# Expert weights of a mixture-of-experts kernel sent in pairs of slabs

### Which function is being tuned?

```python
def _hier_moe(h, w_rg, b_rg, w_re, b_re, w_gate, w_up, w_down):
    ...   # per token one group of 8 experts, of which the best two; their weights "gate"
    def expert_block(args):
        xb, e = args
        hb = jax.nn.silu(xb @ w_gate[e]) * (xb @ w_up[e])     # 1024 -> 512
        return hb @ w_down[e]                                 # 512 -> 1024
    ...

def first_block(x, ...):
    for i in range(DEPTH):                                    # DEPTH = 2
        ...                                                   # front: attention, convolution, w_out
        h2 = _rms_norm(x, norm_ffn[i])
        x = x + _hier_moe(h2, ...)
        g_ple = jax.nn.sigmoid(_rms_norm(x, norm_ple[i]) @ w_ple_gate[i])
        x = x + g_ple * (p[i] @ w_ple_proj[i])
```

### What was edited?

The expert slabs lie in memory by twos, so that partition p of both slabs is one row of 32 KB. Slabs 12 to 91 of each layer are sent two at a time, 4 MB in one transfer, into two neighbouring slots; the unit that holds `late` (slots 6 and 11) goes as two single transfers, of 16 KB rows. A pair is sent when both slots are free, and both slabs of it wait for the whole pair. The first twelve expert slabs, which fill the slots as the front frees them, are sent singly, and out of order (`sooner`), so that each lies where the cycle of pairs wants it; the last four are sent singly too. The slots of the front's slabs are a fixed turn (`FRONT_RING`) in place of the least recently filled one.

```diff
+FRONT_RING = ((5, (0, 1, 2, 3), 4), (2, (4, 5, 0, 1), 3))
...
+    def add_pair(self, s, at):
+        i = len(self.slot)
+        before = max((self.last[k] for k in (s, s + 1)), key=lambda k: self.at[k])
+        self.count[s] += 1
+        for n in range(2):
+            self.slot.append(s + n)
+            self.before.append(before)
+            self.last[s + n] = i + n
...
+            self.sent.append((s, self.count[s]))
+            self.twin.append(n == 0)
     def expert(self, layer, m):
+        if m < CYCLE:
+            return self.first[layer, "moe"] + self.sooner[layer].index(m)
         return self.first[layer, "moe"] + m + (m >= MOE_SLABS - FC)
...
-        cycle = [s.slot[i] for i in done]
-        cycle = [RING + 3] + cycle[:3] + [RING + 1, RING + 4, cycle[3], RING + 2, RING] + cycle[4:] + [LATE]
...
-        for m in range(MOE_SLABS):
-            if m == MOE_SLABS - FC:
-                s.add((l, "ple"), [cycle[m % CYCLE]], P, 1, PLE // P * (D + T), m0 + MOE_SLABS)
-            s.add((l, "moe"), [cycle[(m + (m >= MOE_SLABS - FC)) % CYCLE]], P, 1, SLAB, m0 + m)
+        units = [(RING, LATE), pairs[0:2], pairs[2:4], (RING + 3, RING + 4), (RING + 1, RING + 2), tuple(sorted((a, b)))]
+        place = [k for unit in units for k in unit]
+        early = [RING + 3, *pairs[0:3], RING + 1, RING + 4, pairs[3], RING + 2, RING, b, a, LATE]
+        s.sooner[l] = [place.index(k) for k in early]
+        for m, k in zip(s.sooner[l], early):
+            s.add((l, "moe"), [k], P, 1, SLAB, m0 + m)
+        single = MOE_SLABS - FC
+        for m in range(CYCLE, single):
+            k = place[m % CYCLE]
+            if LATE in units[m % CYCLE // 2]:
+                s.add((l, "moe"), [k], P, 1, SLAB, m0 + m)
+            elif m % 2 == 0:
+                s.add_pair(k, m0 + m)
+        s.add((l, "ple"), [place[single % CYCLE]], P, 1, PLE // P * (D + T), m0 + MOE_SLABS)
+        for m in range(single, MOE_SLABS):
+            s.add((l, "moe"), [place[(m + 1) % CYCLE]], P, 1, SLAB, m0 + m)
...
-        both = np.concatenate([gu, dn], axis=1).reshape(QUADS * QUAD_SLABS, P, SLAB)
+        both = np.concatenate([gu, dn], axis=1).reshape(MOE_SLABS // 2, 2, P, SLAB).transpose(0, 2, 1, 3).reshape(MOE_SLABS, P, SLAB)
...
+            if m < MOE_SLABS:
+                both = self.twins(layer)[m // 2]
+                if self.slabs.twin[i]:
+                    to = self.ring[:, s:s + 2] if s < RING else self.extra[:, s - RING:s - RING + 2]
+                    sp.dma_start(to.rearrange("p s n -> p (s n)"), both).then_inc(self.landed[s], 16)
+                else:
+                    sp.dma_start(self.slot(s)[:], both[:, m % 2 * SLAB:(m % 2 + 1) * SLAB]).then_inc(self.landed[s], 16)
+                self.issued += 1 + self.slabs.twin[i]
+                continue
...
     def wait(self, pe, i):
-        pe.wait_ge(self.landed[self.slabs.slot[i]], 16 * self.slabs.nth[i])
+        s, n = self.slabs.sent[i]
+        pe.wait_ge(self.landed[s], 16 * n)
         return self.view(i)
```

More of the change, by code:

```diff
@@ L246, in __init__ @@
         self.count = {s: 0 for s in range(CYCLE)}
+        self.sent, self.twin = [], []
         self.first = {}
+        self.sooner = {}
     def add(self, name, slots, rows, chunks, cols, at=None):
@@ L259, in add @@
         self.at.append(i if at is None else at)
+        self.sent.append((s, self.count[s]))
+        self.twin.append(False)
+    def add_pair(self, s, at):
[6 more added lines that the diff above has]
+            self.last[s + n] = i + n
+            self.shape.append((P, 1, SLAB))
+            self.at.append(at + n)
+            self.nth.append(self.count[s])
+            self.sent.append((s, self.count[s]))
+            self.twin.append(n == 0)
     def expert(self, layer, m):
+        if m < CYCLE:
+            return self.first[layer, "moe"] + self.sooner[layer].index(m)
         return self.first[layer, "moe"] + m + (m >= MOE_SLABS - FC)
@@ L277, in plan @@
     for l in range(DEPTH):
[L278 to L284, removed]
+        a, pairs, b = FRONT_RING[l]
+        turn = [a, *pairs, b]
+        names = ["q", "cu", "cg", "k", "v"] + ["gab"] * 4 + ["y_a", "y_b"] + ["w_out"] * 2
+        for n, name in enumerate(names):
+            s.add((l, name), [turn[n % RING]], P, AC if name in ("y_a", "y_b") else DC, D if name in ("y_a", "y_b") else BANK)
         m0 = len(s.slot)
-        done = [s.first[l, "gab"] + 2, s.first[l, "gab"] + 3, s.first[l, "y_a"], s.first[l, "y_b"], m0 - 2, m0 - 1]
-        cycle = [s.slot[i] for i in done]
-        cycle = [RING + 3] + cycle[:3] + [RING + 1, RING + 4, cycle[3], RING + 2, RING] + cycle[4:] + [LATE]
         guard = {RING + 1: s.first[l, "y_a"], RING + 4: s.first[l, "y_a"], RING + 2: s.first[l, "y_b"], RING: s.first[l, "w_out"]}
         s.last.update(guard)
-        for m in range(MOE_SLABS):
-            if m == MOE_SLABS - FC:
-                s.add((l, "ple"), [cycle[m % CYCLE]], P, 1, PLE // P * (D + T), m0 + MOE_SLABS)
-            s.add((l, "moe"), [cycle[(m + (m >= MOE_SLABS - FC)) % CYCLE]], P, 1, SLAB, m0 + m)
+        units = [(RING, LATE), pairs[0:2], pairs[2:4], (RING + 3, RING + 4), (RING + 1, RING + 2), tuple(sorted((a, b)))]
[14 more added lines that the diff above has]
+            s.add((l, "moe"), [place[(m + 1) % CYCLE]], P, 1, SLAB, m0 + m)
         tail = ring if l < DEPTH - 1 else range(3, RING)
@@ L431, in issue @@
                 sp.wait_ge(*self.guard[i])
+            at = self.slabs.at[i]
+            layer = max((l for l in range(DEPTH) if at >= self.slabs.first[l, "moe"]), default=None)
+            m = MOE_SLABS if layer is None else at - self.slabs.first[layer, "moe"]
+            if m < MOE_SLABS:
[7 more added lines that the diff above has]
+                continue
             n = chunks * cols // 2 if i == 0 else 0
@@ L434, in issue, with twins @@
                 sp.dma_start(self.slot(s)[0:rows, 0:n], self.stream[0, 0:rows, 0:n]).then_inc(self.opened, 16)
-            sp.dma_start(self.slot(s)[0:rows, n:chunks * cols], self.stream[self.slabs.at[i], 0:rows, n:chunks * cols]).then_inc(self.landed[s], 16)
+            sp.dma_start(self.slot(s)[0:rows, n:chunks * cols], self.stream[at, 0:rows, n:chunks * cols]).then_inc(self.landed[s], 16)
             self.issued += 1
+    def twins(self, layer):
+        m0 = self.slabs.first[layer, "moe"]
+        return self.stream[m0:m0 + MOE_SLABS].rearrange("(q a) p n -> q (a p n)", a=2).rearrange("q (p n) -> q p n", p=P)
     def wait(self, pe, i):
-        pe.wait_ge(self.landed[self.slabs.slot[i]], 16 * self.slabs.nth[i])
+        s, n = self.slabs.sent[i]
+        pe.wait_ge(self.landed[s], 16 * n)
         return self.view(i)
@@ L1487, in over_block @@
         filled, emptied = self.filled, self.emptied
-        m0 = store.slabs.first[layer, "moe"]
-        slabs = store.stream[m0:m0 + MOE_SLABS].rearrange("(q j) p n -> q j p n", j=QUAD_SLABS)
+        twins = store.twins(layer).rearrange("(q j) p n -> q j p n", j=QUAD_SLABS // 2)
         ident = self.const[:, C_ID:C_ID + P]
@@ L1503, in _ @@
                     for m in range(QUAD):
[L1504 to L1510, removed]
+                        waits = ((filled["down"], q * (4 * QUAD) + (m * 4 + 4)), (self.gate_used, q * QUAD + (m + 1)),
+                                 (filled["gate_up"], q * (4 * QUAD) + (m * 4 + 8)))
+                        for piece, (ready, value) in enumerate(waits):
+                            sp.wait_ge(ready, value)
+                            to = (down_w if piece == 2 else gate_w).rearrange("p (j b) n -> p b j n", b=2)
+                            for b in range(2):
+                                at = b * SLAB + m * D
+                                one = twins[bass.ds(q, 1), :, :, at:at + D].rearrange("b j p n -> p (b j) n")
+                                w = one[:, DC // 2:] if piece == 2 else one[:, 0:DC // 2, piece * FF:(piece + 1) * FF]
+                                sp.dma_start(to[:, b], w).then_inc(self.over_landed, 16)
             @block.tensor
@@ L1526, in _ @@
                 with pe.Fori(0, EXPERTS) as e:
-                    pe.wait_ge(self.over_landed, e * 48 + 16)
+                    pe.wait_ge(self.over_landed, e * 96 + 32)
                     for f in range(FC):
@@ L1532, in _ @@
                     mm.then_inc(self.gate_used, 1)
-                    pe.wait_ge(self.over_landed, e * 48 + 32)
+                    pe.wait_ge(self.over_landed, e * 96 + 64)
                     for f in range(FC):
@@ L1537, in _ @@
                         mm.then_inc(filled["gate_up"], 1)
-                    pe.wait_ge(self.over_landed, e * 48 + 48)
+                    pe.wait_ge(self.over_landed, e * 96 + 96)
                     pe.wait_ge(emptied["gate_up"], e * 4 + 8)
```

### What does the profiler show before the change?

The page is one execution under the profiler, slowest core; times in us unless marked ns, Lnnn a source line. Parts: engine busy times, 40 slices in busy tenths (PEclk is TensorE's granted clock), DMA queues, the critical chain, the costliest instruction groups (busy, mean ns, idle before and its releaser), DMA issues. The chain is left out here.

```text
span 1980.4 us, 21134 instructions
## 1 busy us (share of the span) xinstructions
PE 1702.6 (86%) x9146; PEld 1114.5 (56%) x9146; DVE 548.5 (28%) x1131; ACT 343.9 (17%) x734; POOL 0.2 (0%) x4
## 2 busy tenths in 40 slices
PE   9999985676666999999665766589999999999999
PEld 8788631132222877884121222168888877888744
DVE  4853210010000676431000000036565433210000
ACT  2241200000000323311000000012341434110000
POOL 0000000000000000000000000000000000000000
PEclk9999998888888999999887888899999999999999
DMA  8446899999999744489999999983343433334341
GB/s 360 164 170 281 344 428 427 429 426 428 427 427 428 316 165 170 163 319 428 428 428 428 425 428 428 427 355 142 116 147 135 141 113 113 125 131 165 133 170 64
DMA packets 40609, 561.45 MB, mean 284 GB/s; under 512 B 4640, under 2 KB 4896, under 8 KB 6048
## 3 DMA queue, kind: packets, MB, share of 16 engines
q1 hardware_dynamic: 40512, 560.04, 69.7%
HBM read 558.97 MB, written 1.05 MB: 283 GB/s over the span
## 5 line engine op out<-in xcount | busy, mean ns | idle before, releaser
L1741 PE MATMUL ps<-late,ring 128*128 128x256 f32 (+1 forms) x1312 | 288.4, 381 | 0.0
L1741 PEld LDWEIGHTS ps<-late,ring 128*128 128x128 f32 (+1 forms) x1312 | 245.9, 188 | 40.7 <-issue 3.3
L611 PE MATMUL ps<-late,ring 128*128 128x256 f32 x1088 | 239.5, 380 | 0.0
L1296 PE MATMUL ps<-l_extra,hB 128*32 128x512 f32 x1024 | 158.9, 749 | 90.4 <-DMA l_extra<-in_stream 88.6
L611 PEld LDWEIGHTS ps<-late,ring 128*128 128x128 f32 x1088 | 205.6, 190 | 31.1 <-issue 3.7
L1296 PE MATMUL ps<-ring,hB 128*32 128x512 f32 x1024 | 139.2, 672 | 70.7 <-DMA ring<-in_stream 70.7
L1296 PEld LDWEIGHTS ps<-l_extra,hB 128*32 128x32 f32 x1024 | 33.8, 124 | 195.0 <-issue 116.6
L1296 PEld LDWEIGHTS ps<-ring,hB 128*32 128x32 f32 x1024 | 31.8, 116 | 158.3 <-issue 119.0
L2008 PE MATMUL ps<-ring 128*128 128x512 f32 x256 | 110.0, 592 | 0.0
L1054 DVE SCALAR_TENSOR_TENSOR l_extra<-l_extra,lpar 128x256 f32<-128x256 f32 x232 | 102.1, 482 | 3.6
L1308 PE MATMUL ps<-ring,hB 128*32 128x512 f32 x512 | 69.4, 667 | 36.9 <-DMA ring<-in_stream 36.9
(11 more groups left out here) (337 smaller groups left out, 1725.7 us busy)
## 6 DMA issues: line engine op xcount, KB each, us to landing
ring<-in_stream SPq DMA_DIRECT2D x156, 2048.0 KB, 36.1
l_extra<-in_stream SPq DMA_DIRECT2D x80, 2048.0 KB, 49.0
late<-in_stream SPq DMA_DIRECT2D x16, 2048.0 KB, 49.3
ring<-in_stream SPq DMA_DIRECT2D x6, 1792.0 KB, 21.1
ring<-in_stream SPq DMA_DIRECT2D x4, 1344.0 KB, 8.0
ring<-in_stream SPq DMA_DIRECT2D x2, 1764.0 KB, 9.6
l_extra<-in_stream SPq DMA_DIRECT2D x2, 1280.0 KB, 48.3
ring<-in_stream SPq DMA_DIRECT2D x2, 1024.0 KB, 8.0
```

Source lines behind the costliest of these rows:

```text
L611: mm = self.nc.tensor.matmul(out[:, m * T:(m + 1) * T], w[:, k, c * P:(c + 1) * P], src[:, k, :], start=(k == 0), stop=(k == kc - 1))
L1296: mm = nc.tensor.matmul(out[js, :], x_slots[:, c, js], w[:, 0, j * D + at:j * D + at + FF], start=(c == 0), stop=(c == DC - 1))
L1741: mm = nc.tensor.matmul(out[0:width, m * T:(m + 1) * T], w[:, k, (c0 + m) * width:(c0 + m + 1) * width], src[:, k, :], start=(k == 0), sto ...
```

### How fast was the old version?

| | value |
|---|---|
| median of three runs | 1982.85 us |
| the profiled execution's own time | 1982.21 us |
| its span | 1980.4 us |
| granted TensorE clock, mean | 0.946 |
| TensorE busy | 1702.6 us (86%) |
| VectorE, ScalarE busy | 548.5 us, 343.9 us |
| moved by DMA | 561.45 MB in 40609 packets |
| HBM read rate over the span | 283 GB/s |

### Did it help?

New time over old: 0.9974, so close to no change.

The changed kernel takes 1976.39 us (median of nine runs, 1975.55 to 1977.95) against 1982.45 us of the kernel before in the same comparison. The ratio is 0.9974, with a 95% interval of 0.9966 to 0.9982: 3.6 to 6.7 us less. The profiled execution took 1976.98 us, its span is 1975.2 us against 1980.4.

The account below looks back on a forecast made before the run. The prediction took full DMA engines at 427 GB/s to bound the kernel where the change acts. A gain of 5.2 us less 0.6 us lost gave -4.6 us, so 1978.3 us, between 1973.5 and 1984.5.

Parts of the forecast that it names:

- a fixed part of its packets or its transfers: Expert slabs sent as pairs: halving this part gains about 0.04 us a slab, 5.2 us over 132 slabs.
- the 1.6%: From 300 to 620 us: the gap from 434 to 427 GB/s, taken as the fixed part of a slab's 4.91 us.
- slab 1: Start of the experts: sent at 213.2 us, lands about 221, first matmul at 218.9, so it waits hardly at all.
- the 0.3 us: Start of each layer's pairs: charge for slots coming free by pairs, 0.3 us a layer; nothing in steady state.
- The forecast against it: 32 KB rows run no faster, and late pairs leave 2 to 3 us holes per layer: 1988 us; slower by over 0.2%: 0.11.
- The sum of -4.6 us: Whole kernel: 5.2 us gained on the expert slabs less 0.6 us lost, giving 1978.3 us.
- the gain of 5.2 that was forecast: Expert slabs sent as pairs: about 0.04 us a slab over 132 slabs, all of it on the path.
- 0.6 had been charged: Start of the pairs in both layers: loss from slots coming free by pairs, 0.3 us a layer.

Follow-up runs that it names:

- pairs in short rows: The changed kernel with the old layout in memory, each pair still one transfer but in 16 KB rows: 1980.9 us, 0.9996 of the kernel before.
- the new plan of slots alone: The changed kernel's slab order and slot turn, but every slab sent singly in 16 KB rows from the old layout: 1982.02 us, 0.9999 of the kernel before.

### Why was the prediction right?

The main cause is the size of the packets, each of which carries one row of a slab. In packets of 8 to 32 KB the runs show some 9 ns for each packet beside its bytes, and the change halves the number of packets of 132 of the 192 expert slabs. In each layer the stretch in which the DMA engines are full, and TensorE waits for slabs, became 2.3 us shorter (421.5 to 419.2 us). With the same pairs in the same slots, but in rows of 16 KB, it stayed at 421.4 us, and the kernel took 1980.9 us, 0.9996 of the kernel before (0.9987 to 1.0005), where rows of 32 KB gave 1976.39 us and 0.9974 (0.9966 to 0.9982). The layout in memory alone is not the cause: the single slabs of the changed kernel, in the new layout but in 16 KB rows, took 4.89 us each as before. Rows of 8 KB in the kernel before made it 5.7 to 6.5 us longer in each layer, and the kernel 11.2 us.

One number carries both directions. With rows of 8 KB each of the 16 engines has 8 packets more for a slab, which then takes 4.98 us in place of 4.91: 0.07 / 8 = 9 ns a packet. With pairs each engine has 8 packets fewer for two slabs, 33 x 8 = 264 in a layer, and 2.3 us / 264 is 9 ns again. The times between landings say it without the ends of the stretches: a pair in 32 KB rows landed every 9.717 us, one in 16 KB rows every 9.79 (medians), and 0.073 / 8 is 9 ns; single slabs landed every 4.971 us in 8 KB rows and 4.894 in 16 KB rows, and 0.077 / 8 is 10 ns. Whether the DMA engines or the memory take this time is not shown.

Point by point:

- That the kernel would be 4.6 us faster, at 1978.3 us in a range from 1973.5 to 1984.5: 1976.39 us were measured, 6.1 us less than before.
- That the transfers bound the kernel where the change acts: right. The engines were full before and after, at 427 and 429 to 430 GB/s.
- That a part of the 4.91 us of a slab is a fixed part of its packets or its transfer, put at 1.6% from the gap between the best slices (434 GB/s) and the mean (427), and that half of it, 0.04 us a slab and 5.2 us in all, is gained: right in size, as the stretches gave 2.3 us / 66 = 0.035 us a slab and 4.6 us in all, and 0.073 / 2 = 0.037 us a slab by the landings. The prediction left open whether it is a packet or a transfer that costs. It is the packet: with half the transfers but the old rows the stretches were 0.1 to 0.2 us shorter than before, and at most 0.05 us shorter than with single transfers in the same slots. That the 1.6% came so near is luck, though. The best of forty slices of 8 us does not measure the fixed part of a packet: it depends on which packets are counted into a slice, and with pairs the slices scatter from 393 to 461 GB/s around 429. The durations of single packets, 613 ns for 16 KB and 1215 ns for 32 KB, were the better one: 2 x 613 - 1215 = 11 ns for each packet saved.
- That the second expert slab, slab 1, now in the late slot and sent last, is waited for hardly at all: right. In the first layer TensorE's weight load waited 0.19 us for it with pairs in short rows, and not at all in the changed kernel. With the new plan of slots alone, or with pairs in short rows, the stretch was 421.4 us and not longer than before.
- That freeing the slots by pairs costs 0.3 us a layer at the start and nothing later: the 0.3 us had no working, and it missed at both ends. At the start pairs in short rows cost nothing that can be seen. Later there was a cost that the prediction put at nothing. TensorE's pauses were twice as long (up to 6.9 us) and its granted clock lower (0.82 against 0.86). That was free while it still waited for slabs, but in the profiled execution it reached the second layer's last down slab 0.7 us after that had landed, where it had waited for this slab before. With pairs in short rows it waited for it too (0.91 us), so how often this cost comes is open.
- The forecast against it, that a long row would run no faster and a hole at the start of each layer would lead to 1988 us: neither part happened. The first pair was issued at 230.46 us, while the two single refills before it landed at 229.84 and 235.99, and the DMA share was 0.99 from 225 to 230 us and 1.01 from 230 to 235.
- The sum of -4.6 us is what the full stretches gave, but partly by luck. From refill to landing the two stretches became 2.31 and 2.95 us shorter, 5.3 in all, for the gain of 5.2 that was forecast; the 0.7 us lost at the end of the second stand where 0.6 had been charged, for another reason. The medians differ by 6.1 us, with an interval of 3.6 to 6.7. What lies between 4.6 and 6.1 is not settled. Spells of TensorE at half speed, which fall elsewhere in each execution, moved parts of the two profiled ones by up to 1.7 us either way, which is the size of the difference; that they fall less often in the changed kernel was not shown.

The Trainium skill, DMA: Bandwidth & Descriptors, section "Why small descriptors are slow (HBM only)", gives each packet a fixed overhead of about 3 cycles of a bus inside the DMA engine. If that bus runs at the 850 MHz that the same page gives for the fabric, this is 3.5 ns, an estimate. The runs here show a fixed part, but of 9 ns, and the measurement decides.

### What carries over to other kernels?

- Where a stretch is bound by full DMA engines, count packets (rows), not only bytes. Here each packet cost 9 ns: 1.5% of a 16 KB row and 0.7% of a 32 KB row. What longer rows bring where the engines are not full was not measured.
- Joining transfers without longer rows gained nothing that can be told here (ratio 0.9996, 0.9987 to 1.0005), where some ten slabs were queued. The longer row needs neighbours in memory and in the buffer, and coarser freeing. With a queue 49 us deep, and the first and last slabs single, both cost next to nothing here; a shorter queue was not tried.
- For a gain of a few tenths of a per cent, measure the stretch between two events in both traces (421.5 against 419.2 us) rather than the whole time, whose single runs scatter by 2 to 5 us. Look whether the last event was really waited for: in the second layer it was not, and the 419.28 us hold 0.7 us of TensorE's own time. The median time from landing to landing (9.79 against 9.717 us a pair) is steadier still: it was the same in both layers to 0.003 us.

### What did the runs show of the hardware?

- The fixed part of a packet stays visible at sizes where it might be thought away: a packet took 613 ns with 16 KB and 1215 ns with 32 KB, 11 ns less than twice as long.
- A completion write takes 9 ns in the DMA engines' records, but leaving it out saved nothing that can be seen with full engines: 9.79 us for one transfer of two slabs in 16 KB rows, and 2 x 4.894 = 9.788 us for two transfers.
- With rows of 8 KB the queue was less deep. A slab landed 33.2 us after its issue (median, ring) against 50.5 us in the same stretch before, and the issuing instruction itself lasted 4.6 us, about the time of one slab, where it takes 0.33 us with an open queue. 33.2 / 4.98 = 6.7 slabs of 16 packets for each engine are 107 packets; before, 50.5 / 4.91 = 10.3 slabs of 8 are 82, close to what the 12 slots allow. So it seems, as an estimate from these two runs, that an engine's queue takes somewhat over 100 packets and the issuer then waits; no run tried a third size. It cost nothing here, as the engines were full (101.0%), but it could hold back an issuer that has other work to send.
- The Trainium skill, DMA: Bandwidth & Descriptors, section "Where 436 GB/s comes from", puts the limit of the ports into SBUF at 435.2 GB/s. The trace agrees as far as it goes: 427 GB/s with 16 KB rows and 429 to 430 with five sixths of the slabs in 32 KB rows stay under it. The same section has a load from HBM bound at about 358 GB/s, the bandwidth of one memory stack divided by its two cores. Only one core ran here, and it read at 427 to 430 GB/s for 420 us at a time, twice; for a core by itself the measurement decides.
